# Adding the chosen experts' rows into the residual by accumulating DMAs

## The chip, the cores and the metric

The kernel runs on one Trainium2 chip, on eight cores. Cores 2b and 2b+1 hold the two halves of batch b: each computes the 1024 latent tokens of its half and reads the other half and the context. The cores exchange nothing. The metric is the device time of the slowest core in microseconds, as the median of several runs.

## What is computed

One layer of a diffusion backbone, for x (4, 2048, 2048): token mixing (retention heads and latent attention, one output projection), a residual with a LayerNorm, a mixture of 32 experts of which each token takes two, and a second residual with a LayerNorm. All in float32 outside the matmuls. What matters here is the end:

```python
mix = jnp.concatenate([ret, from_heads(att)], -1) @ w_o
h = layer_norm(DEEPNORM_ALPHA * x + mod_x[2][:, None] * mix, ln1_w, ln1_b)
y = moe(modulate(h, mod_x[3], mod_x[4]))
x_out = layer_norm(DEEPNORM_ALPHA * h + mod_x[5][:, None] * y, ln2_w, ln2_b)
```

`moe` adds, for each token, the outputs of two experts, each with its own weight. DEEPNORM_ALPHA is 2 to the power 1/4. `layer_norm` takes mean and variance over the 2048 features of a token.

## The kernel before, in words

Each core holds its 1024 tokens as eight tiles of 128 tokens, one token on each partition. After the first LayerNorm, h of tile t stands in `acc[t]` (128 x 2048 float32, 1 MB), and stays in SBUF to the end.

The experts run as a loop over NTILE = 47 tiles (`SEQ`): 32 tiles of one expert each, and 15 more for experts that have over 128 tokens. For each tile GpSimd gathers the tokens (`gather`, L507) and loads three weight blocks into a ring of five buffers (`load_static`, L483 and L485, and `load_over`, L492); most of these loads cast float32 to bfloat16 on the way, and 28 read blocks that were cast earlier (`ewc`). TensorE transposes the tokens (L1091), ScalarE and VectorE copy half of them each out of PSUM (`tokens_out`, L1424 and L2043), and TensorE multiplies by gate (L1100), up (L1106) and down (L1121). ScalarE applies Silu to the gate (`sgt`, L1432). VectorE scales each down projection by the token's weight and by the modulation (L2063) into `yt`, and GpSimd writes the rows to `y2d` in HBM (`scatter`, L514), each row at the place 2 * token + choice. So `y2d` holds, for each token, two rows of 2048 float32.

The tail comes behind the last scatter. SyncE loads `L2W` and `L2B` (L606, L607), waits until all scatters have landed (`d_y0`, `d_y1`), and loads for each tile t the first chosen expert's rows and the second's (c = 0, 1) into `yy[t % 4]`, 16 loads of 1 MB (L615). With four slots, the loads of tile t wait for VectorE's use of tile t - 4. VectorE's loop (from L2066) does for tile i:

- `yy0` (L2070): acc = ALPHA * acc + yy[.., 0]
- `yy1` (L2074): acc = acc + yy[.., 1], and the sum over the features with it
- for tile i - 1, `summed` (L1893, L1895): mean, and mean squared less the mean square, which is the variance with its sign reversed
- for tile i - 2, `inverse` (L1469, L1471): 1 / sd, and - mean / sd
- for tile i - 3, `how` and `hb` (L2087, L2089): acc * L2W, then + L2B

ScalarE's loop (from L1436) does `hosq` (L1440), the mean square of tile i, `hosd` (L1443), the square root of tile i - 1, and `ho` (L1447), which normalises tile i - 2. GpSimd stores each tile when `hb` is done (L553), and waits for the stores.

The order on each engine is written out by hand in `pool_program`, `sync_program`, `tensor_program`, `scalar_program` and `vector_program`; an engine runs its list in order, and waits on semaphores. `at(semaphore, event)` is the count at which an event has happened. `settle()` waits until the engine's own earlier instructions are done, where one reads what another wrote.

Of the kernel before, what the change touches and what calls it, by code (L numbers as in the profile page):

```python
# [8 lines left out]
F32 = mybir.dt.float32  # L9
BF16 = mybir.dt.bfloat16  # L10
U32 = mybir.dt.uint32
AF = mybir.ActivationFunctionType
# [39 lines left out]
class Count:  # L52
# [8 lines left out]
    def up(self, sem, *event, by=1):  # L61
        self.value[sem] = self.value.get(sem, 0) + by
        self.at_event[(sem,) + event] = self.value[sem]
        return by

    def at(self, sem, *event):
        if self.known is None:
            return 1
        return self.known[(sem,) + event]
# [68 lines left out]
def program(known):  # L138
# [46 lines left out]
    def tile(name, kb, shape, dt=BF16, parts=128):  # L185
        t = nc.alloc_sbuf_tensor_at(name, [parts] + list(shape), dt, offset=base + int(kb * 1024))
        width[t.name] = int(np.prod(shape))
        return t
# [160 lines left out]
    yt = [tile("yt%d" % i, kb, [2048], F32) for i, kb in enumerate((57, 105))]  # L349
    L2W = tile("L2W", 41, [2048], F32)  # L350
    L2B = tile("L2B", 49, [2048], F32)
    yy = [tile("yy%d" % i, kb, [2, 2048], F32) for i, kb in enumerate((73, 89, 139, 155))]

    st = ExitStack()
    with st:
# [30 lines left out]
        def pool_program(e):  # L386
# [161 lines left out]
            scatter(NTILE - 2)  # L548
            scatter(NTILE - 1)

            for t in range(8):
                e.wait_ge(S["dve"], at("dve", "hb", t))
                e.dma_start(out=out.ap()[t * 128:(t + 1) * 128, :], in_=acc[t][:, :]).then_inc(S["d_out"], up("d_out", "out", t, by=16))  # L553
            e.wait_ge(S["d_out"], 128)

        def sync_program(e):
            e.dma_start(out=cT[:, :], in_=cT_in.ap()).then_inc(S["d_cT"], 16)
# [47 lines left out]
            e.wait_ge(S["pe"], at("pe", "down", 4 * NTILE - 1))  # L605
            e.dma_start(out=L2W[:, :], in_=bass.AP(ln2_w, 0, [[0, 128], [1, 2048]])).then_inc(S["d_L2"], 16)  # L606
            e.dma_start(out=L2B[:, :], in_=bass.AP(ln2_b, 0, [[0, 128], [1, 2048]])).then_inc(S["d_L2"], 16)  # L607
            e.wait_ge(S["d_y0"], C.now("d_y0"))
            e.wait_ge(S["d_y1"], C.now("d_y1"))
            for t in range(8):  # L610
                for c in range(2):
                    s = "d_yy%d" % (4 * c + t % 4)
                    if t >= 4:
                        e.wait_ge(S["dve"], at("dve", "yy%d" % c, t - 4))
                    e.dma_start(out=yy[t % 4][:, c, :], in_=bass.AP(y2d, (t * 256 + c) * D, [[2 * D, 128], [1, D]])).then_inc(S[s], up(s, "y%d" % c, t, by=16))  # L615


        def tensor_program(e):
            e.wait_ge(S["dve"], at("dve", "sTb"))
# [505 lines left out]
        def scalar_program(e):  # L1125
            def a(i, *event):
                i.then_inc(S["act"], up("act", *event))
# [293 lines left out]
            def tokens_out(n):  # L1421
                e.wait_ge(S["pe"], at("pe", "xgT", n, 0))
                for kc in range(8):
                    a(e.activation(out=xgT[n % 2][:, kc, :], in_=psb[0][:, kc * 128:(kc + 1) * 128], func=AF.Identity,  # L1424
                                   scale=modsT[:, 3, kc:kc + 1], bias=modsT[:, 2, kc:kc + 1]), *(("xgT", n) if kc == 7 else ("xgTx", n, kc)))

            tokens_out(0)
            for n in range(NTILE):
                e.wait_ge(S["pe"], at("pe", "gate", n))
                if n >= 2:  # L1430
                    e.wait_ge(S["dve"], at("dve", "hid", n - 2))
                a(e.activation(out=sgt[n % 2][:, :], in_=ps[2][:, :], func=AF.Silu), "sgt", n)  # L1432
                if n + 1 < NTILE:
                    tokens_out(n + 1)

            for i in range(10):  # L1436
                if i < 8:
                    e.wait_ge(S["dve"], at("dve", "yy1", i))
                    settle()
                    a(e.activation(out=hoj[:, :], in_=acc[i][:, :], func=AF.Square, scale=D ** -0.5, accum_out=STT[:, i, 1:2]), "hosq", i)  # L1440
                if 1 <= i < 9:
                    e.wait_ge(S["dve"], at("dve", "hovar", i - 1))
                    a(e.activation(out=STT[:, i - 1, 3:4], in_=STT[:, i - 1, 4:5], func=AF.Sqrt, scale=-1.0, bias=EPSC[:, 0:1]), "hosd", i - 1)  # L1443
                if i >= 2:
                    t = i - 2
                    e.wait_ge(S["dve"], at("dve", "honmr", t))
                    a(e.activation(out=acc[t][:, :], in_=acc[t][:, :], func=AF.Identity, scale=STT[:, t, 3:4], bias=STT[:, t, 4:5]), "ho", t)  # L1447

        def vector_program(e):
            def v(i, *event):  # L1450
                i.then_inc(S["dve"], up("dve", *event))

            def settle():
                e.wait_ge(S["dve"], C.now("dve"))
# [13 lines left out]
            def inverse(s, c_mean, c_rstd, c_nmr, *event):  # L1468
                v(e.reciprocal(out=STT[:, s, c_rstd:c_rstd + 1], in_=STT[:, s, c_rstd:c_rstd + 1]), event[0] + "r", *event[1:])  # L1469
                settle()  # L1470
                v(e.scalar_tensor_tensor(out=STT[:, s, c_nmr:c_nmr + 1], in0=STT[:, s, c_mean:c_mean + 1], scalar=-1.0, in1=STT[:, s, c_rstd:c_rstd + 1], op0=ALU.mult, op1=ALU.mult), *event)  # L1471
# [419 lines left out]
            def summed(s, name, t):  # L1891

                v(e.tensor_scalar(out=STT[:, s, 2:3], in0=STT[:, s, 0:1], scalar1=1.0 / D, scalar2=None, op0=ALU.mult), name + "mean", t)  # L1893
                settle()
                v(e.scalar_tensor_tensor(out=STT[:, s, 4:5], in0=STT[:, s, 2:3], scalar=STT[:, s, 2:3], in1=STT[:, s, 1:2], op0=ALU.mult, op1=ALU.subtract), name + "var", t)  # L1895
# [167 lines left out]
                    v(e.scalar_tensor_tensor(out=yt[n % 2][:, c * 512:(c + 1) * 512], in0=ps[5 + q % 3][:, :], scalar=GSL[:, SLOT[n]:SLOT[n] + 1],  # L2063
                                             in1=G2[:, c * 512:(c + 1) * 512], op0=ALU.mult, op1=ALU.mult), "y", q)

            for i in range(11):  # L2066
                if i < 8:
                    s = "d_yy%d" % (i % 4)
                    e.wait_ge(S[s], at(s, "y0", i))
                    v(e.scalar_tensor_tensor(out=acc[i][:, :], in0=acc[i][:, :], scalar=ALPHA, in1=yy[i % 4][:, 0, :], op0=ALU.mult, op1=ALU.add), "yy0", i)  # L2070
                    s = "d_yy%d" % (4 + i % 4)
                    e.wait_ge(S[s], at(s, "y1", i))
                    settle()
                    v(e.scalar_tensor_tensor(out=acc[i][:, :], in0=acc[i][:, :], scalar=1.0, in1=yy[i % 4][:, 1, :], op0=ALU.mult, op1=ALU.add, accum_out=STT[:, i, 0:1]), "yy1", i)  # L2074
                if 1 <= i < 9:
                    e.wait_ge(S["act"], at("act", "hosq", i - 1))
                    settle()
                    summed(i - 1, "ho", i - 1)
                if 2 <= i < 10:
                    e.wait_ge(S["act"], at("act", "hosd", i - 2))  # L2080
                    inverse(i - 2, 2, 3, 4, "honmr", i - 2)
                if i >= 3:
                    t = i - 3
                    e.wait_ge(S["act"], at("act", "ho", t))
                    if t == 0:
                        e.wait_ge(S["d_L2"], 32)
                    v(e.tensor_tensor(out=acc[t][:, :], in0=acc[t][:, :], in1=L2W[:, :], op=ALU.mult), "how", t)  # L2087
                    settle()
                    v(e.tensor_tensor(out=acc[t][:, :], in0=acc[t][:, :], in1=L2B[:, :], op=ALU.add), "hb", t)  # L2089

        with nc.Block() as block:
            @block.gpsimd
# [169 lines left out]
```

## Time and profile before

| | us |
|---|---|
| median of 3 runs | 2670.93 |
| lowest and highest run | 2656.18 and 2703.33 |
| the profiled execution, its own time | 2669.39 |
| its span, first to last instruction of the slowest core (core 4) | 2667.8 |
| spans of the eight cores | 2587.9 to 2667.8 |
| busy on core 4: TensorE, VectorE, ScalarE, GpSimd | 1681.2, 1131.4, 758.4, 255.6 |

The profile is one execution, seen on the slowest core. Its times count from the first instruction. The profiled execution's own time is a little over its span. Busy times are sums over a whole engine; where in the 2668 us they lie is told by the rows further down.

### The profile page before, as it was taken

The numbers are of one execution on the slowest core, as the hardware profiler recorded it, in microseconds if no ns is written. First come the engines' busy times: TensorE is split into PE (matmuls) and PEld (weight loads), VectorE is DVE, ScalarE is ACT, GpSimd is POOL, SyncE is SP. The second block draws the span as 40 slices with busy tenths as digits, with TensorE's granted clock in tenths as the row PEclk, the third lists the DMA queues.
The fourth block names the chain that finished last, engine by engine and source line by source line (L and its number), as shares of the span: only waits on it lengthen the run. The fifth ranks groups of instructions, "written<-read, shape, count | busy, mean of one in ns | idle before, by whom it ended". The sixth has DMA issues, their size and how long they took to land.

```text
span 2667.8 us, 30028 instructions; the slowest of 8 cores (2587.9 to 2667.8 us)
## 1 busy us (share of the span) xinstructions
PE 1681.2 (63%) x9424; PEld 819.2 (31%) x9564; DVE 1131.4 (42%) x2401; ACT 758.4 (28%) x1593; POOL 255.6 (10%) x332
## 2 busy tenths in 40 slices
PE   1259977787777888889526435646664746565620
PEld 1224453334433443334223212313331323222210
DVE  4343523455546777775853212312231323122248
ACT  3413524344444555530341101111111111111113
POOL 0000000000001000000002111212211212111100
PEclk9569988899999999999757777878887878788765
DMA  8999899998899999965657999999999999999974
GB/s 216 174 184 129 146 157 114 134 119 118 123 116 164 136 148 140 148 147 134 114 147 135 232 174 167 216 177 214 228 213 173 219 186 223 166 242 177 212 289 203
DMA packets 58552, 457.15 MB, mean 171 GB/s; under 512 B 20512, under 2 KB 20512, under 8 KB 28448
## 3 DMA queue, kind: packets, MB, share of 16 engines
q0 software_dynamic: 45008, 396.20, 83.8%
q1 hardware_dynamic: 13392, 59.02, 6.6%
q8 instruction: 83, 1.36, 0.2%
q14 instruction: 69, 0.57, 0.1%
HBM read 909.48 MB, written 120.59 MB: 386 GB/s over the span
## 4 chain that ended last, share of the span: by engine, by line
PE 35%; DMA 33%; DVE 14%; issue 7%; ACT 5%; another core or an unknown queue 4%; DVEq 1%; SPq 0%; POOL 0%; ACTq 0%; POOLq 0%
DMA ring<-ewc 11%; PE ps L652 8%; DMA ring<-ew_gate 7%; PE ps L1106 5%; PE ps L1121 4%; DMA ring<-ew_down,oix 4%; PE ps L1039 3%; PE ps L1100 3%; DMA wada<-w_ada 2%; DVE rec L1825 2%; PE ps L1003 2%; PE ps L987 2%; DMA ring<-ew_up 2%; DMA wkvD<-w_own 2%
## 5 line engine op out<-in xcount | busy, mean ns | idle before, releaser
L1106 PE MATMUL ps<-ring,xgT 128*128 128x512 bf16 x752 | 231.1, 476 | 178.6 <-DMA ring<-ew_up 140.6
L1121 PE MATMUL ps<-ring,hidT 128*128 128x512 bf16 x705 | 201.2, 449 | 214.2 <-DMA ring<-ew_down 168.8
L2052 DVE TENSOR_TENSOR hid<-ps,sgt 128x512 bf16<-128x512 f32 x47 | 32.5, 691 | 633.8 <-PE ps L1106 633.8
L1424 ACT ACTIVATE xgT<-ps,modsT 128x128 bf16<-128x128 bf16 x376 | 136.2, 467 | 418.6 <-PE ps L1091 418.6
L1100 PE MATMUL ps<-ring,xgT 128*128 128x512 bf16 x751 | 189.5, 411 | 74.2 <-DMA ring<-ew_gate 46.3
L2063 DVE SCALAR_TENSOR_TENSOR yt<-ps,gsl,G 128x512 f32<-128x512 f32 x188 | 136.5, 746 | 202.6 <-PE ps L1121 198.2
L1378 ACT ACTIVATE pt<-ps 128x512 bf16<-128x512 f32 x288 | 165.4, 599 | 147.6 <-PE ps L987 123.6
L1432 ACT ACTIVATE sgt<-ps 128x512 f32<-128x512 f32 x47 | 28.1, 597 | 575.8 <-PE ps L1100 575.7
L1106 PEld LDWEIGHTS ps<-ring,xgT 128*128 128x128 bf16 x752 | 85.9, 117 | 321.4 <-issue 275.3
L1121 PEld LDWEIGHTS ps<-ring,hidT 128*128 128x128 bf16 x752 | 79.9, 112 | 320.4 <-issue 273.3
L1100 PEld LDWEIGHTS ps<-ring,xgT 128*128 128x128 bf16 x752 | 77.0, 104 | 181.7 <-issue 108.8
L652 PE MATMUL ps<-wkvD,xm_own 128*128 128x512 bf16 x499 | 123.3, 405 | 11.7 <-DMA wkvD<-w_own 9.0
L1843 DVE TENSOR_TENSOR sumd<-sumd,pt 128x512 f32<-128x512 f32 x176 | 121.8, 692 | 19.6 <-DVE sumd L1843 0.9
L986 PE MATMUL ps<-qnh,knh 128*128 128x512 bf16 x266 | 103.3, 388 | 33.3 <-DVE qnh L1808 16.5
L652 PE MATMUL ps<-wqg,xm_own 128*128 128x512 bf16 x496 | 123.0, 400 | 1.0 <-issue 0.2
L1039 PE MATMUL ps<-wo,mixT 128*128 128x512 bf16 x502 | 112.1, 384 | 5.6 <-DVE mixT L1828 5.1
L987 PE MATMUL ps<-qrT,kpeT 128*128 128x512 bf16 x279 | 109.5, 393 | 6.1 <-ACT pt L1378 3.2
L1003 PE MATMUL ps<-pt,vh 128*128 128x512 bf16 x288 | 110.7, 393 | 1.1 <-ACT pt L1378 0.8
L2043 DVE TENSOR_SCALAR xgT<-ps,modsT 128x128 bf16<-128x128 bf16 x376 | 98.5, 333 | 0.2 <-DVE gsl L2037 0.2
L1488 DVE TENSOR_TENSOR t1D<-ps,rr 128x256 f32<-128x256 f32 x64 | 27.2, 424 | 158.0 <-ACT vt L1261 90.9
L626 PE MATMUL ps<-sTb,wada 128*128 128x2 bf16 x512 | 15.7, 165 | 105.7 <-DMA wada<-w_ada 105.7
L652 PEld LDWEIGHTS ps<-wkvD,xm_own 128*128 128x128 bf16 x512 | 51.7, 104 | 72.4 <-issue 25.7
(380 smaller groups left out, 2631.4 us busy)
## 6 DMA issues: line engine op xcount, KB each, us to landing
ring<-ewc POOLq DMA_DIRECT2D x28, 2048.0 KB, 37.1
ring<-ew_up POOLq DMA_DIRECT2D x23, 2048.0 KB, 23.8
ring<-ew_down POOLq DMA_DIRECT2D x23, 2048.0 KB, 36.3
ring<-ew_gate POOLq DMA_DIRECT2D x22, 2048.0 KB, 18.7
wlate<-w_late POOLq DMA_DIRECT2D x16, 2048.0 KB, 23.2
ewc<-ew_gate POOLq DMA_DIRECT2D x10, 2048.0 KB, 38.3
ewc<-ew_up POOLq DMA_DIRECT2D x9, 2048.0 KB, 53.7
ewc<-ew_down POOLq DMA_DIRECT2D x9, 2048.0 KB, 37.0
```

Of the source, the lines that this page charges most:

```text
L652: m = e.matmul(ps[b][:, 0:n], lhsT=xm[src][:, kc, t * 128:(t + 1) * 128], rhs=w[:, kc, c0:c0 + n], start=(kc == 0), stop=(kc == 15))
L986: e.matmul(ps[b][:, :], lhsT=knh[h % 2][:, kt * 128:(kt + 1) * 128], rhs=qnh[h % 2][:, qb * 512:(qb + 1) * 512], start=True, stop=False)
L987: m = e.matmul(ps[b][:, :], lhsT=kpeT[:, kt * 128:(kt + 1) * 128], rhs=qrT[:, h, qb * 512:(qb + 1) * 512], start=False, stop=True)
L1003: m = e.matmul(ps[bO][:, :], lhsT=vh[h % 2][:, kt, :], rhs=p[:, :], start=(kt == 0), stop=(kt == 17))
L1039: m = e.matmul(ps[n % 8][:, :], lhsT=mixT[:, kc, t * 128:(t + 1) * 128], rhs=wo[cb % 2][:, kc, :], start=(kc == 0), stop=(kc == 15))
L1100: m = e.matmul(ps[2][:, :], lhsT=xgT[n % 2][:, kc, :], rhs=ring[r][:, kc, :], start=(kc == 0), stop=(kc == 15))
L1106: m = e.matmul(ps[3][:, :], lhsT=xgT[n % 2][:, kc, :], rhs=ring[r][:, kc, :], start=(kc == 0), stop=(kc == 15))
L1121: m = e.matmul(ps[5 + q % 3][:, :], lhsT=hidT[n % 2][:, fc, :], rhs=view(ring[r], fc * 2048 + nb_ * 512, [[1, 512]]), start=(fc == 0), sto ...
L1378: a(e.activation(out=PE_P[n % 8][:, :], in_=ps[E_BANK[("qk", u, kt)]][:, :], func=AF.Exp, scale=ATT_SCALE), "exp", u, kt)
L1424: a(e.activation(out=xgT[n % 2][:, kc, :], in_=psb[0][:, kc * 128:(kc + 1) * 128], func=AF.Identity, scale=modsT[:, 3, kc:kc + 1], bias=mo ...
L1843: v(e.tensor_tensor(out=s[:, :], in0=s[:, :], in1=p[:, :], op=ALU.add), "sum", u, kt)
L2063: v(e.scalar_tensor_tensor(out=yt[n % 2][:, c * 512:(c + 1) * 512], in0=ps[5 + q % 3][:, :], scalar=GSL[:, SLOT[n]:SLOT[n] + 1], in1=G2[:, ...
```

## The change

GpSimd adds the rows of `y2d` into `acc[t]` with accumulating DMAs (`accum_op=ALU.add`) in place of SyncE's loads into `yy`; the `yy` buffers and VectorE's two adding passes go. The second expert's rows of a tile are issued when the first one's have landed, and behind the first rows of the three tiles after it. ScalarE multiplies `acc` by ALPHA inside the expert loop (tiles n = 2 to 9 of the 47), since the accumulates add to what stands there. ScalarE takes the mean too, in a second pass (`homean`) ahead of `hosq`, with the scale 1/D and the accumulator, and no longer normalises. VectorE does (acc - mean) * L2W and then that times 1 / sd plus L2B, two passes. The stores go from GpSimd to SyncE. The semaphores `d_yy0` to `d_yy7` now belong to one tile each.

```diff
-    yy = [tile("yy%d" % i, kb, [2, 2048], F32) for i, kb in enumerate((73, 89, 139, 155))]
@@ pool_program
-            for t in range(8):
-                e.wait_ge(S["dve"], at("dve", "hb", t))
-                e.dma_start(out=out.ap()[t * 128:(t + 1) * 128, :], in_=acc[t][:, :]).then_inc(S["d_out"], up("d_out", "out", t, by=16))
-            e.wait_ge(S["d_out"], 128)
+            e.wait_ge(S["act"], at("act", "scaled", 7))
+            e.wait_ge(S["d_y0"], C.now("d_y0"))
+            e.wait_ge(S["d_y1"], C.now("d_y1"))
+
+            def add_rows(t, c):
+                s = "d_yy%d" % t
+                if c:
+                    e.wait_ge(S[s], at(s, "y", t, 0))
+                e.dma_start(out=acc[t][:, :], in_=bass.AP(y2d, (t * 256 + c) * D, [[2 * D, 128], [1, D]]), accum_op=ALU.add).then_inc(S[s], up(s, "y", t, c, by=16))
+
+            for t in range(11):
+                if t < 8:
+                    add_rows(t, 0)
+                if t >= 3:
+                    add_rows(t - 3, 1)
@@ sync_program
-            e.wait_ge(S["d_y0"], C.now("d_y0"))
-            e.wait_ge(S["d_y1"], C.now("d_y1"))
             for t in range(8):
-                for c in range(2):
-                    s = "d_yy%d" % (4 * c + t % 4)
-                    if t >= 4:
-                        e.wait_ge(S["dve"], at("dve", "yy%d" % c, t - 4))
-                    e.dma_start(out=yy[t % 4][:, c, :], in_=bass.AP(y2d, (t * 256 + c) * D, [[2 * D, 128], [1, D]])).then_inc(S[s], up(s, "y%d" % c, t, by=16))
-
+                e.wait_ge(S["dve"], at("dve", "hb", t))
+                e.dma_start(out=out.ap()[t * 128:(t + 1) * 128, :], in_=acc[t][:, :]).then_inc(S["d_out"], up("d_out", "out", t, by=16))
+            e.wait_ge(S["d_out"], 128)
@@ scalar_program, in the expert loop
                 if n + 1 < NTILE:
                     tokens_out(n + 1)
-
-            for i in range(10):
+                if 2 <= n < 10:
+                    a(e.activation(out=acc[n - 2][:, :], in_=acc[n - 2][:, :], func=AF.Copy, scale=ALPHA), "scaled", n - 2)
+
+            for i in range(9):
                 if i < 8:
-                    e.wait_ge(S["dve"], at("dve", "yy1", i))
+                    s = "d_yy%d" % i
+                    e.wait_ge(S[s], at(s, "y", i, 1))
+                    settle()
+                    a(e.activation(out=hoj[:, :], in_=acc[i][:, :], func=AF.Identity, scale=1.0 / D, accum_out=STT[:, i, 2:3]), "homean", i)
                     settle()
                     a(e.activation(out=hoj[:, :], in_=acc[i][:, :], func=AF.Square, scale=D ** -0.5, accum_out=STT[:, i, 1:2]), "hosq", i)
-                if 1 <= i < 9:
+                if i:
                     e.wait_ge(S["dve"], at("dve", "hovar", i - 1))
                     a(e.activation(out=STT[:, i - 1, 3:4], in_=STT[:, i - 1, 4:5], func=AF.Sqrt, scale=-1.0, bias=EPSC[:, 0:1]), "hosd", i - 1)
-                if i >= 2:
-                    t = i - 2
-                    e.wait_ge(S["dve"], at("dve", "honmr", t))
-                    a(e.activation(out=acc[t][:, :], in_=acc[t][:, :], func=AF.Identity, scale=STT[:, t, 3:4], bias=STT[:, t, 4:5]), "ho", t)
@@ vector_program
-            for i in range(11):
...
+            e.wait_ge(S["d_L2"], 32)
+            for i in range(9):
                 if i < 8:
...
+                    e.wait_ge(S["act"], at("act", "hosq", i))
+                    v(e.scalar_tensor_tensor(out=STT[:, i, 4:5], in0=STT[:, i, 2:3], scalar=STT[:, i, 2:3], in1=STT[:, i, 1:2], op0=ALU.mult, op1=ALU.subtract), "hovar", i)
+                    s = "d_yy%d" % i
+                    e.wait_ge(S[s], at(s, "y", i, 1))
+                    v(e.scalar_tensor_tensor(out=acc[i][:, :], in0=acc[i][:, :], scalar=STT[:, i, 2:3], in1=L2W[:, :], op0=ALU.subtract, op1=ALU.mult), "how", i)
+                if i:
+                    t = i - 1
+                    e.wait_ge(S["act"], at("act", "hosd", t))
+                    v(e.reciprocal(out=STT[:, t, 3:4], in_=STT[:, t, 3:4]), "hors", t)
                     settle()
...
+                    v(e.scalar_tensor_tensor(out=acc[t][:, :], in0=acc[t][:, :], scalar=STT[:, t, 3:4], in1=L2B[:, :], op0=ALU.mult, op1=ALU.add), "hb", t)
```

## Rows read from the trace of the kernel before

**Rows 1.** The list of cores: span and mean granted clock.

```profile
core 0: 2664.4 us, clock 0.831
...
core 2: 2587.9 us, clock 0.838
...
core 4: 2667.8 us, clock 0.829
```

**Rows 2.** The chain that ended last, core 4, 2550 to 2668: start, us, what.

```profile
2559.75 10.19 DMA y2d<-yt,dest
2571.38 14.04 DMA yy<-y2d
```

**Rows 3.** The timeline of the tail, core 4: start, us, engine, line, operation.

```profile
2570.06 28.98 SPq L615 DMA_DIRECT2D yy<-y2d  x16
2577.34 2.29 DVE L2070 SCALAR_TENSOR_TENSOR acc<-acc,yy 128x2048 f32<-128x2048 f32 x1 [18.36 <-DMA yy<-y2d]
...
2657.79 2.29 DVE L2089 TENSOR_TENSOR acc<-acc,L2B 128x2048 f32<-128x2048 f32 x1
2660.64 0.53 POOL L553 DMA_DIRECT2D out<-acc  x1 [4.07 <-DVE acc L2089]
```

**Rows 4.** Groups, shapes kept apart, 2540 to 2670: busy us, mean ns, idle before.

```profile
L2074 DVE SCALAR_TENSOR_TENSOR acc<-acc,yy 128x2048 f32<-128x2048 f32 x8 | 18.3, 2292 | 1.2 <-DMA yy<-y2d 0.6
L2087 DVE TENSOR_TENSOR acc<-acc,L2W 128x2048 f32<-128x2048 f32 x8 | 18.3, 2292 | 0.0
L2089 DVE TENSOR_TENSOR acc<-acc,L2B 128x2048 f32<-128x2048 f32 x8 | 18.3, 2292 | 0.8
L2070 DVE SCALAR_TENSOR_TENSOR acc<-acc,yy 128x2048 f32<-128x2048 f32 x8 | 18.3, 2287 | 19.1 <-DMA yy<-y2d 19.1
L1447 ACT ACTIVATE acc<-acc,stats 128x2048 f32<-128x2048 f32 x8 | 16.7, 2082 | 2.9 <-DVE stats L1471 2.9
L1440 ACT ACTIVATE hoj<-acc 128x2048 bf16<-128x2048 f32 x8 | 15.3, 1910 | 68.1 <-DVE acc L2074 61.7 <-DVE stats L1893 6.4
...
L1443 ACT ACTIVATE stats<-stats,epsc 128x1 f32<-128x1 f32 x8 | 2.3, 283 | 1.9 <-DVE stats L1469 1.9
...
L1895 DVE SCALAR_TENSOR_TENSOR stats<-stats 128x1 f32<-128x1 f32 x8 | 1.8, 219 | 0.9
...
L1440 ACT ACTIVATION_READ_ACCUMULATOR hoj<-acc 128x1 f32 x8 | 1.5, 186 | 0.0
...
L1469 DVE RECIPROCAL stats<-stats 128x1 f32<-128x1 f32 x8 | 1.3, 157 | 0.0
```

**Rows 5.** Stretches of core 4: length, busy by engine, PEclk, DMA share, GB/s.

```profile
2050.00:2075.00 25.00, 16.29 (x70) 7.12 (x72) 6.13 (x14) 3.02 (x9) 3.15 (x4) 0.75 1.00 190
2570.00:2580.00 10.00, 0.00 (x0) 0.00 (x0) 2.32 (x2) 0.00 (x0) 0.00 (x0) 0.50 0.88 291
2585.00:2600.00 15.00, 0.00 (x0) 0.00 (x0) 13.67 (x20) 8.96 (x9) 0.00 (x0) 0.50 1.01 415
2622.00:2650.00 28.00, 0.00 (x0) 0.00 (x0) 26.40 (x26) 12.11 (x11) 1.61 (x3) 0.50 0.27 112
```

**Rows 6.** Expert loop: timeline of ScalarE and TensorE near 2510, ScalarE's waits 1500 to 2560.

```profile
2505.27 2.90 ACT L1424 ACTIVATE xgT<-ps,modsT 128x128 bf16<-128x128 bf16 x8 [3.25 <-PE ps L1091]
...
2510.42 3.62 PE L1100 MATMUL ps<-ring,xgT 128*128 128x512 bf16 x16
...
2514.19 0.60 ACT L1432 ACTIVATE sgt<-ps 128x512 f32<-128x512 f32 x1 [6.02 <-PE ps L1100]
...
ACT sgt L1432 <- PE ps L1100: 529.5, 43, 28.0
```

**Rows 7.** DMA issues, 2560 to 2570: queue, operation, count, us to landing.

```profile
y2d<-yt,dest POOLq DMA_INDIRECT x1, 10.2
```

More of the change, by code:

```diff
@@ L2064, in vector_program @@
                                              in1=G2[:, c * 512:(c + 1) * 512], op0=ALU.mult, op1=ALU.mult), "y", q)
-            for i in range(11):
+            e.wait_ge(S["d_L2"], 32)
+            for i in range(9):
                 if i < 8:
[L2068 to L2072, printed above, removed]
-                    settle()
[L2074 to L2089, printed above, removed]
```

## The prediction

> **What bounds the kernel now.** Read the list of cores first: core 4 ends last, 2667.8 us after its start, and the cores end up to 80 us apart [rows 1]. The profiled execution took 2669.39 us against its own span of 2667.8, and the median of the three runs is 2670.93; I add my difference to that median. The change touches only what follows the last down projection, and eight passes of ScalarE inside the expert loop, so I read those two places of core 4.
>
> The chain of waits shows how the last stretch begins: the last scatter into y2d is issued at 2559.75 and the stretch waits 10.19 us for it to land; then come 14.04 us of the loads into yy, and behind these no transfer stands in the chain any more, only VectorE's passes [rows 2]. At 2570.06 SyncE issues the first load of the rows into yy; VectorE gets the first at 2577.34 and then works until the last `hb` at 2657.79 + 2.29 = 2660.08. The last store is issued at 2660.64 and the span ends at 2667.8 [rows 3]. So the tail behind the scatter is 97.7 us: 7.3 waiting for rows, 82.7 of VectorE, 7.7 for issue, store and end. That VectorE is the bound is to be seen in the groups: four passes of 2.29 us for each of eight tiles (lines 2070, 2074, 2087, 2089), 73.2 us, against 15.3 + 16.7 us of large passes on ScalarE (L1440, L1447) [rows 4]. The stretches show the DMA engines: full, at 415 GB/s, from 2585 to 2600, while rows and first stores move, but at a share of 0.27 from 2622 to 2650 [rows 5]. Once the rows are in, the transfers have nothing to do and VectorE alone sets the pace.
>
> **What goes.** The two adding passes of each tile (lines 2070 and 2074) leave VectorE: 8 x 2 x 2.29 = 36.6 us. ScalarE's normalising pass (2.08 us x 8) goes; a mean pass like `hosq` (1.91 + 0.19 = 2.10 us) comes in its place [rows 4]. VectorE keeps two large passes, now both with a per-partition scalar. Their cost I take from lines 2070 and 2074, which are the same instruction at the same shape: 2.29 us, the same as the tensor-tensor pass. Per tile VectorE then has 2 x 2.29 + 0.22 + 0.16, with the short gaps between dependent instructions about 5.1 us; ScalarE 2 x 2.10 + 0.28 and gaps, about 4.8 us. Both are half of today's 10.2 us.
>
> **Alpha on ScalarE, inside the expert loop.** Eight passes of about 2.08 us (the row of L1447, same operands), one in each of tiles 2 to 9 behind the copies of the next tile's tokens. What can it delay? Only `sgt` of the next tile, which waits for that tile's gate matmuls. These start no earlier than the token copies end, and last 3.62 us even at the fast clock and with weights at hand; in the tile shown the copies end at 2508.17 and `sgt` starts at 2514.19 [rows 6]. 2.08 fits into 3.62, so the cost is 0. Over the loop ScalarE waits 529.5 us for gate matmuls [rows 6]. If that cover failed everywhere it would be 8 x 2.08 = 16.6 us.
>
> **The stores move from GpSimd's queue to SyncE's.** Eight of them, each with 0.53 us of issue on GpSimd today [rows 3]; I leave that at the same on SyncE (it could save at most those 0.5 us, of the last store alone). SyncE has nothing else left by then: L2W and L2B are issued ahead. Each store waits for its `hb`, as before. GpSimd gets 16 accumulates in their place; its waits for alpha (long done) and for the scatters are what SyncE waited for before, so the first accumulate is issued at 2570.1. The slots of yy and SyncE's waits for them go: they hid under VectorE, no gain by themselves.
>
> **The accumulates.** Here the trace of before has no such operation. 16 of them, 1 MB each, read rows from HBM and also read acc in SBUF, and write acc. Bounds, per MB: below, a plain load at the measured 415 GB/s, 1.049 MB / 415 = 2.53 us (the read of acc would then be free). Above, the nearest software-queue rows. The casting weight loads keep the engines at a share of 1.00 while only 190 GB/s are written [rows 5]; they too read two bytes for each one written, which would make 5.5 us. The last scatter, 1 MB with other loads beside it, took 10.2 us to land [rows 7]; that is the far end. An accumulate that streams its two reads at the rate of a plain one needs 2 x 2.53 = 5.05 us. I take 5.05: it stands close to the cast loads' 5.5, which is the one row where engines read twice what they write. By the Trainium skill, "Collectives: The Full Stack", section "The bandwidth ceiling: the fold count and why AG ≠ RS ≠ AR", an addition in the DMA engine costs because of its second source read, with a measured ratio of 1.93; no row of before shows it. By that the sixteen would take 78 instead of 81 us.
>
> **The order on the queue.** It is A0 A1 A2 A3 B0 A4 B1 A5 B2 A6 B3 A7 B4 B5 B6 B7 (A the first expert's rows, B the second's). GpSimd waits for A of tile t before it issues B of tile t, but three other accumulates are then queued, 15 us of work, so this new wait leaves no hole. Queued behind it are only later accumulates. Start-up: the stretch from 2570 to 2580 moved 2.9 MB where 4.2 were possible [rows 5], so 3 us are lost. The landings without stores: B0 at 3 + 5 x 5.05 = 28 us after 2570.1, B1 at 38, B2 48, B3 59, B4 69, B5 74, B6 79, B7 at 3 + 81 = 84.
>
> **Stores beside them.** `hb` of tile t waits for `hosd`, which ScalarE takes behind both statistics of tile t+1. So the store of tile t starts some 10 us after B of tile t+1 lands: at 48, 60, 74 and 85 for the first four, shifted as each takes 2.53 us from the accumulates. Four of them fall before B7: +10 us. B7 lands at 94.
>
> **The drain.** Two statistics passes 4.2, `hovar` 0.22, `how` of tile 7 2.29, `hors` and `hb` of tile 6 2.45, `hors` and `hb` of tile 7 2.45: 11.6, with seven small gaps 12 us. Then 7.7 us for store and end as now.
>
> **Sum.** 2570.1 + 94 + 12 + 7.7 = 2683.8 against 2667.8: +16 us. 2670.9 + 16 = **2687 us**. What VectorE gives back is spent on transfers, which become the bound of the tail.
>
> **Rivals.**
>
> A, the accumulates run at the plain rate. For it: only 1 MB comes from HBM in each, and the plain loads filled the engines at 415 GB/s [rows 5]. Against: the cast loads show that a written byte can cost two. Then B0 lands at 3 + 5 x 2.53 = 16 us, its statistics are done at 20, and VectorE runs 8 x 5.1 = 41 us from there, then the last `hors` and `hb`, 2.5: 63.5, + 7.7 = 71.2 instead of 97.7. 26.5 us faster: 2644 us. In the Trainium skill, "DMA: Bandwidth & Descriptors", section "SDMA does more than copy" puts the adder inline with the data stream, which read by itself speaks for this case. The tail cannot give more: even here 53 us are out of reach.
>
> B, slower: the accumulates don't overlap their read, add and write. Three steps of 2.53 are 7.6 us each, 16 x 7.6 = 122; with 3 of start-up, some 12 of stores, 12 and 7.7 the tail is 157 us, +59: 2730. At the scatter's 10.2 us each it is 163 + 3 + 15 + 19.7 = 201, +103: 2774. It decides from about 4.0 us per MB that the kernel is slower at all (the sum above breaks even there), and from 7.4 us that it is so by over 2%. For it: the scatter's landing [rows 7], and that nothing in the trace shows such a transfer at rate. Against: the software queue ran plain and cast transfers at full share [rows 5].
>
> C, the alpha passes aren't hidden, or the tail's length doesn't matter since another core ends last. The first costs at most 16.6 us on top; the second is excluded, as all cores have the same tail and core 4 and core 0 end within 3.4 us [rows 1].
>
> **Chances.** The forecast's mechanism (3.5 to 7.4 us per MB) 0.50; A 0.22; B 0.24; C 0.04. A alone stays within 2% (53 us, about what a measurement of this kernel can tell from no change): faster by over 2% only through scatter of the runs, 0.02. Slower by over 2%: B but for its nearest end, 0.23. Same: 0.75. The range starts at A's 2644 less some scatter of the runs, 2640, and ends at 2755, inside B: about 9.0 us per MB (144 + 3 + 15 + 19.7 = 182, +84).
>
> **What would show it.** In the changed profile: the DMA share near 1.0 from 2570 on until B7 lands, with about 210 GB/s if only written bytes are counted; accumulates landing 5 us apart; VectorE waiting for them before every `how`, so busy at about half in the tail; `sgt`'s waits unchanged and eight rows of 2.08 us in the loop; stores landing from SyncE's queue. If VectorE runs 5.1 us per tile without waits, A holds. If accumulates land 7.5 us or more apart, B does. A hole in the DMA share while GpSimd waits for an A would make the order on the queue wrong; a third `hb` before B3 lands would make the store step wrong.

## The result and the profile after

The changed kernel takes 2677.2 us as the median of 18 runs, and the kernel before 2668.4 us in as many runs beside it. The ratio is 1.0039, with a 95% interval of 1.0022 to 1.0056: 0.39% or 10.4 us slower, within the 2% that count as the same, but clear of the noise of so many runs. The forecast was +16 us. Medians, here and below, are over all runs, while ratios and their intervals leave out the runs in which some cores ran slower at a lower clock, so a ratio can differ from that of the medians.

The list of cores, changed kernel: span and granted clock. Again core 4 ends last, and core 0 close behind it [rows 1].

```profile
core 0: 2657.6 us, clock 0.828
...
core 4: 2673.1 us, clock 0.826
core 5: 2628.1 us, clock 0.831
```

Spans of single cores move by some 10 us from run to run, through the 2500 us ahead of the tail. The tail itself, from the first issue of the rows to the end of the span, can be read on all eight cores of a profile. Before it is 96.7 to 100.9 us, 98.9 on the mean; after it is 108.7 to 110.9, 109.3 on the mean. The difference, 10.4 us, accounts for the whole of the measured ratio, whose interval is 5.9 to 14.9 us. I use this mean tail below, since the timed ratio of a few rounds has an interval of some ten microseconds. It comes from one profile of each kernel, so how far it repeats is not shown; the cores of one profile lie 2 to 7 us apart, and 10 in one run.

The chain that ended last, changed kernel, core 4, 2550 to 2675: start, us, what.

```profile
2554.43 9.41 DMA y2d<-yt,dest
...
2566.18 21.86 DMA acc<-y2d
...
2589.09 42.94 DMA acc<-y2d
...
2632.53 24.13 DMA acc<-y2d
...
2656.79 2.01 ACT hoj L1448 x2
...
2666.55 2.35 DVE acc L2085
```

Where VectorE's passes stood before [rows 2], three pieces of transfer now stand, 89 us in all, and only behind them 12 us of ScalarE and VectorE. The bound of the tail has moved from VectorE to the DMA engines.

The timeline of the same stretch, GpSimd's accumulates, the first statistics pass of three tiles, and the last pass of VectorE.

```profile
2564.44 3.64 POOL L558 DMA_DIRECT2D acc<-y2d  x4 [9.00 <-DMA y2d<-yt,dest]
2573.85 1.74 POOL L558 DMA_DIRECT2D acc<-y2d  x2 [5.78 <-DMA acc<-y2d]
2578.81 1.75 POOL L558 DMA_DIRECT2D acc<-y2d  x2 [3.22 <-DMA acc<-y2d]
2583.69 1.75 POOL L558 DMA_DIRECT2D acc<-y2d  x2 [3.13 <-DMA acc<-y2d]
2588.55 1.75 POOL L558 DMA_DIRECT2D acc<-y2d  x2 [3.11 <-DMA acc<-y2d]
2593.07 1.91 ACT L1448 ACTIVATE hoj<-acc 128x2048 bf16<-128x2048 f32 x1 [49.53 <-DMA acc<-y2d]
...
2602.90 1.91 ACT L1448 ACTIVATE hoj<-acc 128x2048 bf16<-128x2048 f32 x1 [5.74 <-DMA acc<-y2d]
...
2656.79 1.91 ACT L1448 ACTIVATE hoj<-acc 128x2048 bf16<-128x2048 f32 x1 [2.84 <-DMA acc<-y2d]
...
2666.55 2.35 DVE L2085 SCALAR_TENSOR_TENSOR acc<-acc,stats,L2B 128x2048 f32<-128x2048 f32 x1
```

The landings on GpSimd's queue can be read from GpSimd's own waits. They end with the landings of A0, A1, A2 and A3 (A is the first expert's rows of a tile, B the second's), the last three at 2578.81, 2583.69 and 2588.55: 4.9 us apart. ScalarE's first pass over a tile starts when its B has landed: B0 28.6 us after the first issue, B1 38.5, B7 92.4. The last `hb` ends at 2668.90, and the span 4.2 us later, at 2673.1; before, these were 7.7 us [rows 3].

Stretches, changed kernel, core 4: length, busy time of each engine, PEclk, DMA share, GB/s.

```profile
2570.00:2590.00 20.00, 0.00 (x0) 0.00 (x0) 0.00 (x0) 0.00 (x0) 6.69 (x8) 0.50 1.03 215
2590.00:2612.00 22.00, 0.00 (x0) 0.00 (x0) 7.28 (x6) 9.58 (x10) 2.03 (x3) 0.50 1.03 214
2612.00:2650.00 38.00, 0.00 (x0) 0.00 (x0) 16.15 (x15) 17.08 (x21) 1.73 (x2) 0.50 1.03 255
```

The engines are full, and carry 215 GB/s of written bytes while only accumulates run, against 415 for plain loads at a share of 1.01 [rows 5]. 1.049 MB at 215 GB/s is 4.88 us, and on all eight cores the landings of A0 to A3 are 4.9 to 5.2 us apart. There is no hole in the share, so the wait of B for A costs nothing in this order. VectorE, which was busy for 9.4 us of every 10 [rows 5], is idle for more than half.

Groups, shapes kept apart, changed kernel, core 4, 2545 to 2675: busy us, mean ns, idle before.

```profile
L2085 DVE SCALAR_TENSOR_TENSOR acc<-acc,stats,L2B 128x2048 f32<-128x2048 f32 x8 | 18.8, 2351 | 0.8
L2079 DVE SCALAR_TENSOR_TENSOR acc<-acc,stats,L2W 128x2048 f32<-128x2048 f32 x8 | 18.8, 2344 | 0.0
L1448 ACT ACTIVATE hoj<-acc 128x2048 bf16<-128x2048 f32 x8 | 15.3, 1909 | 82.1 <-DMA acc<-y2d 82.1
...
L558 POOL DMA_DIRECT2D acc<-y2d x16 | 14.1, 1087 | 63.9 <-DMA acc<-y2d 54.9 <-DMA y2d<-yt,dest 9.0
...
L2076 DVE SCALAR_TENSOR_TENSOR stats<-stats 128x1 f32<-128x1 f32 x8 | 1.8, 219 | 75.2 <-ACT hoj L1450 72.7 <-ACT stats L1453 2.5
```

Four passes of VectorE per tile [rows 4] have become two, and it waits 75.2 us for ScalarE, which waits 82.1 us for the rows.

### The profile page after: what moved, and what is told of

Same layout as the page of the kernel before. It is cut to its first block, busy times and chain, and to the rows that moved or that the text cites. A ratio compares the mean times of both kernels' runs of the same rounds, so it can differ in the third digit from the quotient of the medians.

```text
span 2673.1 us, 30097 instructions; the slowest of 8 cores (2598.3 to 2673.1 us)
## 1 busy us (share of the span) xinstructions
PE 1706.5 (64%) x9564; PEld 818.9 (31%) x9564; DVE 1094.5 (41%) x2361; ACT 772.8 (29%) x1609; POOL 266.1 (10%) x340
## 4 chain that ended last, share of the span: by engine, by line
DMA 37%; PE 35%; DVE 11%; issue 6%; ACT 5%; another core or an unknown queue 4%; POOL 0%; DVEq 0%; SPq 0%; ACTq 0%; POOLq 0%
DMA ring<-ewc 11%; PE ps L657 8%; DMA ring<-ew_gate 7%; PE ps L1111 5%; PE ps L1126 5%; DMA ring<-ew_down,oix 4%; PE ps L1044 3%; PE ps L1105 3%; DMA acc<-y2d 3%; DMA wada<-w_ada 2%; DVE rec L1831 2%; PE ps L991 2%; PE ps L1008 2%; DMA ring<-ew_up 2%
## 5 line engine op out<-in xcount | busy, mean ns | idle before, releaser
L1126 PE MATMUL ps<-ring,hidT 128*128 128x512 bf16 x752 | 223.8, 464 | 199.4 <-DMA ring<-ew_down 160.6
L1111 PE MATMUL ps<-ring,xgT 128*128 128x512 bf16 x752 | 223.6, 464 | 176.9 <-DMA ring<-ew_up 143.7
L1105 PE MATMUL ps<-ring,xgT 128*128 128x512 bf16 x752 | 190.7, 412 | 68.0 <-DMA ring<-ew_gate 47.6
L991 PE MATMUL ps<-qnh,knh 128*128 128x512 bf16 x288 | 112.3, 390 | 35.7 <-DVE qnh L1814 16.5
L631 PE MATMUL ps<-sTb,wada 128*128 128x2 bf16 x512 | 15.6, 165 | 106.4 <-DMA wada<-w_ada 106.4
```

The lines of the kernel that those rows point to most:

```text
L991: e.matmul(ps[b][:, :], lhsT=knh[h % 2][:, kt * 128:(kt + 1) * 128], rhs=qnh[h % 2][:, qb * 512:(qb + 1) * 512], start=True, stop=False)
L1105: m = e.matmul(ps[2][:, :], lhsT=xgT[n % 2][:, kc, :], rhs=ring[r][:, kc, :], start=(kc == 0), stop=(kc == 15))
L1111: m = e.matmul(ps[3][:, :], lhsT=xgT[n % 2][:, kc, :], rhs=ring[r][:, kc, :], start=(kc == 0), stop=(kc == 15))
L1126: m = e.matmul(ps[5 + q % 3][:, :], lhsT=hidT[n % 2][:, fc, :], rhs=view(ring[r], fc * 2048 + nb_ * 512, [[1, 512]]), start=(fc == 0), sto ...
```

## Experiments

Eleven kernels were run beside the kernel before, in three sets, each set on one chip. The mean tail over the eight cores is given for each; 98.9 is before, 109.3 the changed kernel.

**What an accumulate costs.** The same sixteen transfers, without the addition. `acc` is overwritten, so this kernel leaves out the residual and the first expert's rows:

```diff
-in_=bass.AP(y2d, ...), accum_op=ALU.add)
+in_=bass.AP(y2d, ...))
```

> The changed kernel with its sixteen accumulates turned into plain copies of the same rows on the same queue (acc is overwritten: the residual and the first expert's rows are left out of the sum). Theory (an accumulate costs the engines two reads): copies 2.5 to 2.7 us per MB, the DMA engines move about 400 GB/s of written bytes, tail of core 4 71 to 78 us from the first copy to the end against 108.7, so about 33 us faster than the changed kernel and 20 to 26 us faster than the kernel before; VectorE and ScalarE at about 5 us per tile become the bound. Rival (the software queue or the strided rows set the 4.87 us, not the addition): copies stay at 4.5 us or more and the tail stays above 100 us.

Measured: 2626.8 us, ratio to the kernel before 0.9917 (0.9901 to 0.9932), mean tail 76.7 us, 78.9 on core 4. Stretches of core 4, plain copies (columns as above):

```profile
2545.00:2555.00 10.00, 0.00 (x0) 0.00 (x0) 0.00 (x0) 0.00 (x0) 3.15 (x6) 0.50 1.01 328
2555.00:2565.00 10.00, 0.00 (x0) 0.00 (x0) 2.38 (x2) 4.00 (x4) 1.57 (x3) 0.50 0.98 249
2565.00:2575.00 10.00, 0.00 (x0) 0.00 (x0) 3.58 (x5) 7.57 (x8) 0.53 (x1) 0.50 1.00 374
2575.00:2585.00 10.00, 0.00 (x0) 0.00 (x0) 8.25 (x7) 6.39 (x9) 1.06 (x2) 0.50 1.01 393
```

GpSimd's issues on core 5 of the same run, whose waits end with landings:

```profile
2522.42 1.04 POOL L558 DMA_DIRECT2D acc<-y2d  x2 [1.43 <-DMA acc<-y2d]
2525.06 1.05 POOL L558 DMA_DIRECT2D acc<-y2d  x2 [1.60 <-DMA acc<-y2d]
2527.55 1.04 POOL L558 DMA_DIRECT2D acc<-y2d  x2 [1.44 <-DMA acc<-y2d]
```

With the same queue and the same rows, full engines move 249 to 393 GB/s on core 4, and the tail is 32.6 us shorter. On core 5 the copies land 2.5 to 2.6 us apart, as fast as the plain loads before, so the queue and the shape of the rows are not what makes 4.88 us. But the copies are not steady: the gaps between the first landings are 2.5 to 4.6 us over the eight cores, at a share near 1.0 all the while, and no run shows what slows them. On core 4 the expected 2.5 to 2.7 us per MB and 400 GB/s were missed, and its tail of 78.9 stands above the 71 to 78 expected (the cores lie between 73.8 and 83.4). The ratio between an accumulate and a copy is 1.93 against the best copies, and less against the others. The run bounds what free additions could give: 22 us over the kernel before.

**By bytes or by elements.** `yt` and `y2d` in bfloat16: an accumulate reads half as much from HBM, adds and writes as much as before.

```diff
-    y2d = nc.dram_tensor("y2d", [2 * NTOK, D], F32, kind="Internal")
+    y2d = nc.dram_tensor("y2d", [2 * NTOK, D], BF16, kind="Internal")
-    yt = [tile("yt%d" % i, kb, [2048], F32) for i, kb in enumerate((57, 105))]
+    yt = [tile("yt%d" % i, kb, [2048]) for i, kb in enumerate((57, 105))]
```

> The changed kernel with yt and y2d in bfloat16, so that an accumulate reads 0.5 MB from HBM and 1 MB of acc and writes 1 MB; the scatters carry half too. (The experts' rows are rounded to bfloat16.) Theory (time goes by bytes read): 3.65 us per accumulate instead of 4.87, tail about 90 us, 15 to 22 us faster than the changed kernel. Rival one (the adder takes its time per element, whatever is read): 4.9 us per accumulate, tail 106 to 109 us. Rival two (a cast beside the addition breaks the stream): over 5.5 us per accumulate, tail over 118 us.

Measured: 2608.3 us, ratio to before 0.9805 (0.9785 to 0.9824), mean tail 88.0 us. The tail is as expected, 21.3 us shorter than the changed kernel's. The whole kernel is some 52 us faster than before, so about 62 us faster than the changed one, where 15 to 22 were expected: the other 40 lie ahead of the tail, where the halved scatters had no place in the sum. Stretches of core 4 while only accumulates run, and GpSimd's issues:

```profile
2540.00:2550.00 10.00, 0.00 (x0) 0.00 (x0) 0.00 (x0) 0.00 (x0) 3.86 (x5) 0.50 1.04 280
2550.00:2560.00 10.00, 0.00 (x0) 0.00 (x0) 2.42 (x2) 4.00 (x4) 2.61 (x3) 0.50 1.06 285
```

```profile
2542.36 1.75 POOL L558 DMA_DIRECT2D acc<-y2d  x2 [2.00 <-DMA acc<-y2d]
2546.21 1.75 POOL L558 DMA_DIRECT2D acc<-y2d  x2 [2.10 <-DMA acc<-y2d]
2550.01 1.75 POOL L558 DMA_DIRECT2D acc<-y2d  x2 [2.05 <-DMA acc<-y2d]
```

Landings are 3.8 us apart, and 1.049 MB at 283 GB/s is 3.7 us; 3.65 was expected from bytes read, 4.9 from elements alone. Put as bytes read, the three kinds of transfer agree: 1 MB in 2.53 us is 415 GB/s (plain), 2 MB in 4.88 us is 430, 1.5 MB in 3.7 us is 425. Halving the source took 1.2 us off, so the whole source costs 2.4 us, and 2.5 us per MB of `acc` remain. That remainder may be the read of `acc` or the addition of its elements: both are the same in every accumulate here, and no run separates them. What is shown is the price, and that the source's part goes by its bytes. By the Trainium skill, "Collectives: The Full Stack", section "The bandwidth ceiling: the fold count and why AG ≠ RS ≠ AR", the add of a reduce-scatter is slow for its second source read and not for its arithmetic, with a measured ratio of 1.93. The ratio here agrees, 4.88 / 2.53 = 1.93, and so does the bfloat16 run, though neither excludes the other account.

**The other parts of the change, alone.** First alpha, on the kernel before:

```diff
+                if 2 <= n < 10:
+                    a(e.activation(out=acc[n - 2][:, :], in_=acc[n - 2][:, :], func=AF.Copy, scale=ALPHA), "scaled", n - 2)
-                    v(e.scalar_tensor_tensor(out=acc[i][:, :], in0=acc[i][:, :], scalar=ALPHA, in1=yy[i % 4][:, 0, :], ...
+                    v(e.scalar_tensor_tensor(out=acc[i][:, :], in0=acc[i][:, :], scalar=1.0, in1=yy[i % 4][:, 0, :], ...
```

> The kernel before with the eight alpha passes of ScalarE put into the expert loop and a factor of 1.0 in VectorE's first adding pass; nothing else. Theory (hidden behind the gate matmuls): within 0.2% of the kernel before, eight passes of 2.1 us in the loop. Rival (each delays the loop): up to 16.6 us slower, 0.6%.

Measured: ratio 0.9989 (0.9970 to 1.0007), mean tail 98.4 us. A group of ScalarE in the expert loop of this kernel (busy us, mean ns, idle before):

```profile
L1436 ACT ACTIVATE acc<-acc 128x2048 f32<-128x2048 f32 x8 | 15.6, 1945 | 0.0
```

Eight passes of 1.94 us, 15.6 in all, and no loss that can be seen: the interval ends at 1.9 us slower, so 16.6 us are excluded.

Then the stores, on the kernel before. The eight stores and the wait for them stand at the end of SyncE's list instead of GpSimd's:

```diff
@@ sync_program, behind the loads into yy (and gone from pool_program)
+            for t in range(8):
+                e.wait_ge(S["dve"], at("dve", "hb", t))
+                e.dma_start(out=out.ap()[t * 128:(t + 1) * 128, :], in_=acc[t][:, :]).then_inc(S["d_out"], up("d_out", "out", t, by=16))
+            e.wait_ge(S["d_out"], 128)
```

> The kernel before with its eight stores issued by SyncE instead of GpSimd; nothing else. Theory (the 3.5 us by which the end behind the last pass of VectorE is shorter in the changed kernel come from the queue): from the end of the last hb to the end of the span about 4.2 us instead of 7.7, tail about 94 us instead of 97.7, ratio 0.9985 to 1.0. Rival (the 3.5 us come from somewhere else, as an emptier chip at the end): tail stays at 97 to 98 us.

Measured: ratio 0.9996 (0.9975 to 1.0017), too wide for 3.5 us; the profile decides. From the last `hb` to the end of the span there are 4.24 us on the mean of the cores, against 7.83 before, and the mean tail is 95.1. The timeline of core 4, whose span is 2639.7:

```profile
2633.16 2.29 DVE L2089 TENSOR_TENSOR acc<-acc,L2B 128x2048 f32<-128x2048 f32 x1
2635.52 0.33 SPq L614 DMA_DIRECT2D out<-acc  x1
```

Last, everything but the accumulates: both rows of all tiles are loaded plainly, VectorE adds them ahead of the new final passes, and ScalarE's statistics wait for it.

```diff
+                if i < NPLAIN:
+                    for c in range(2):
+                        s = "d_yp%d" % (4 * c + i % 4)
+                        e.wait_ge(S[s], at(s, "y%d" % c, i))
...
+                        v(e.scalar_tensor_tensor(out=acc[i][:, :], in0=acc[i][:, :], scalar=1.0, in1=yy[i % 4][:, c, :], op0=ALU.mult, op1=ALU.add), "yy%d" % c, i)
```

NPLAIN is the number of tiles done in this way, 8 here; the other tiles go as in the changed kernel.

> Everything of the change but the accumulates: both rows of all eight tiles are loaded plainly and added by VectorE, alpha in the expert loop, both statistics on ScalarE, two final passes, stores on SyncE. Theory (VectorE still makes four large passes per tile; only small instructions, the queue of the stores and the order are better): tail 89 to 94 us on the mean of the cores against 98.9 before, ratio 0.997 to 0.999; the accumulates then cost 15 to 20 us in the changed kernel. Rival (the other parts bring nothing or cost, the accumulates alone are not to blame): tail 97 us or more.

Measured: ratio 0.9989 (0.9970 to 1.0008), mean tail 92.2 us. So the other parts are worth 6.7 us of tail, 3.6 of them the stores, and the accumulates cost 109.3 - 92.2 = 17.1. The timed ratio is too wide for 6.7 us, but agrees with it.

**The order on the queue.** B of a tile behind the A of one later tile, and behind none:

```diff
-            for t in range(11):
+            for t in range(9):
                 if t < 8:
                     add_rows(t, 0)
-                if t >= 3:
-                    add_rows(t - 3, 1)
+                if t >= 1:
+                    add_rows(t - 1, 1)
```

> The changed kernel with the second rows of a tile issued behind the first rows of one later tile instead of three. Theory (the 16 accumulates and the stores are bytes through full engines, their order hardly matters): DMA share stays at 1.0, tail 106 to 110 us against 109.3 on the mean of the cores, ratio to the changed kernel within 0.1%. Rival (the wait for a landing opens holes already with one accumulate in flight): 2 us or more of hole per tile, tail over 120 us.

> The changed kernel with the second rows of a tile waiting for the first rows of the same tile directly, nothing issued between. Theory: here the wait costs, since the queue runs empty from the end of an accumulate's transfer to its landing and the next issue, some 3 to 4 us per tile of which the stores fill a part: tail 118 to 130 us, DMA share 0.75 to 0.85 while only accumulates run. Rival (landing and issue are short against 4.87 us and are hidden): tail stays under 112 us.

Measured with one: ratio 1.0069 (1.0033 to 1.0104), mean tail 112.5 us; with none: 1.0174 (1.0127 to 1.0221), mean tail 135.4. Stretches of the first (core 0) and of the second (core 4):

```profile
2560.00:2570.00 10.00, 0.00 (x0) 0.00 (x0) 0.00 (x0) 4.00 (x4) 0.93 (x2) 0.50 1.04 215
...
2600.00:2630.00 30.00, 0.00 (x0) 0.00 (x0) 13.10 (x12) 10.37 (x13) 2.72 (x4) 0.50 1.04 262
```

```profile
2570.00:2600.00 30.00, 0.00 (x0) 0.00 (x0) 9.66 (x8) 8.92 (x10) 3.49 (x4) 0.50 0.83 193
2600.00:2650.00 50.00, 0.00 (x0) 0.00 (x0) 15.51 (x14) 13.37 (x18) 5.26 (x6) 0.50 0.83 196
```

With none between, GpSimd's issues on core 4:

```profile
2557.66 1.74 POOL L558 DMA_DIRECT2D acc<-y2d  x2 [12.10 <-DMA acc<-y2d]
2571.09 1.74 POOL L558 DMA_DIRECT2D acc<-y2d  x2 [11.70 <-DMA acc<-y2d]
2587.37 1.75 POOL L558 DMA_DIRECT2D acc<-y2d  x2 [14.54 <-DMA acc<-y2d]
```

With nothing between A and B the engines stand at a share of 0.83, and the tail is 35.4 us longer, 4.4 us per tile: that is the price of waiting for a landing with an empty queue. It is more than the 118 to 130 us of tail that I expected, and the issues show why. Two accumulates take 13.4 us from 2557.66 to 2571.09, where 2 x 4.88 = 9.8 would do: a hole of nearly 4 us, as expected. With a store beside them they take 16.3 us, that is 2.5 for the store and a hole of 4 as before: the stores don't fill the holes.

With one accumulate between, the share is full and no hole opens. Still the tail is 3.2 us longer, which I did not expect ("hardly matters"). The tiles finish earlier there: on core 0 the fifth `hb` ends 10 us ahead of B7's landing, against 3 us in the changed kernel, so one more store (2.5 us) would run ahead of the last accumulate instead of in the idle drain behind it. This fits most of the size but was not tried by itself.

**Two sums.** If the tail is the longer of two sums, transfers and VectorE, only some of the tiles should be accumulated. Two tiles make 70 against 68 us. NPLAIN = 6, and GpSimd starts its four accumulates when the plain rows of tile 0 have landed:

```diff
+            e.wait_ge(S["d_yp4"], at("d_yp4", "y1", 0))
+            for c in range(2):
+                for t in range(NPLAIN, 8):
+                    add_rows(t, c)
```

> Only the last two tiles (6 and 7) get their rows by accumulating DMAs, issued when the first tile's rows have landed; tiles 0 to 5 load both rows plainly and VectorE adds them; the rest (statistics on ScalarE, two final passes, stores on SyncE) is that of the changed kernel. Theory (the tail is the longer of two sums: transfers 8 x 7.6 + 2 x 4.7 = 70 us, VectorE 6 x 9.7 + 2 x 5.1 = 68 us; the change put all on the first): tail 80 to 86 us, 13 to 18 us faster than the kernel before (0.5 to 0.7%) and 24 us faster than the changed one. Rival (accumulates and plain loads in flight together slow each other, or the first tile comes late): tail 92 us or more, no gain over the kernel before.

Measured: ratio 1.0003 (0.9964 to 1.0041), mean tail 95.4 us: the rival's outcome. What VectorE waited for in the tail of core 4 (total, times, longest):

```profile
DVE acc L2092 <- DMA yy<-y2d: 30.8, 7, 16.6
```

16.6 are the wait for the first rows; the other 14.2 us are waits for the rows of later tiles, at full engines. The accumulates for the last tiles had been let ahead of the plain rows that VectorE needed next. So the start was moved to the landing of tile 3:

```diff
-            e.wait_ge(S["d_yp4"], at("d_yp4", "y1", 0))
+            e.wait_ge(S["d_yp7"], at("d_yp7", "y1", 3))
```

> The kernel with two accumulated tiles (6 and 7), whose accumulates now start when the plain rows of tile 3 have landed instead of tile 0. Theory (in the run before, the accumulates took the engines while VectorE waited for the plain rows of tiles 2 to 4, some 14 us; behind tile 3 four tiles of work lie ready): VectorE waits under 3 us once it has begun, tail 80 to 86 us, 0.4 to 0.7% faster than the kernel before. Rival (the two sums never overlap well, stores and accumulates then hold up tiles 4 and 5): tail 90 us or more.

```profile
DVE acc L2092 <- DMA yy<-y2d: 19.3, 4, 16.5
```

Measured: 2655.0 us against 2664.6 in this set, ratio 0.9951 (0.9921 to 0.9980), mean tail 83.0 us, waits behind the first 2.8 us. This version is 0.5% faster than the kernel before with float32 rows throughout, and its tail is 26.3 us shorter than the changed kernel's; 83.0 is within the 80 to 86 that the two sums gave.

**With bfloat16 rows.** The same with four tiles accumulated (NPLAIN = 4, start behind tile 0), and with none:

> As the kernel with two accumulated tiles, but with yt, y2d and yy in bfloat16 and four tiles (4 to 7) by accumulates: transfers 8 x 5.0 + 4 x 4.9 = 60 us, VectorE 4 x 9.7 + 4 x 5.1 = 59 us. Theory (same two sums, bytes read halved): tail 70 to 77 us, 45 to 55 us faster than the kernel before with what the halved scatters give back in the expert loop. Rival (the gain of bfloat16 rows lies in the loop alone, and the tail is bound by something else): tail 85 us or more, no faster than the bfloat16 run with all tiles accumulated.

> As the run without accumulates, with yt, y2d and yy in bfloat16. Theory (the bfloat16 rows give two things: in the expert loop the scatters move half, worth some 27 us by the runs so far, and in the tail the rows arrive sooner, which VectorE's four passes per tile hide): tail 86 to 92 us, 30 to 38 us faster than the kernel before. Rival (the loop gives nothing and the gain of the first bfloat16 run lay in the accumulates alone): within 0.5% of the kernel before.

Measured with four: ratio 0.9778 (0.9721 to 0.9834), mean tail 70.3 us, the fastest of all relative to the kernel before. With none: ratio 0.9844 (0.9808 to 0.9880), mean tail 89.1. Both tails are as expected. The gains of the whole kernels, some 59 and 41 us, are larger than the 45 to 55 and 30 to 38 expected, but the intervals (44 to 74 and 32 to 51 us) cover these. Of the 41 us (1.56% of 2664.6) of the run with none, 9.8 lie in the tail and some 32 ahead of it. VectorE's passes that write `yt` take 0.75 us in either type, so the gain does not come from them; that it comes from scatters with half the bytes on full engines fits, but was not tried by itself.

## Why the prediction came out

**The forecast of +16 us, measured +10.4.** The mechanism was right: the transfers took the place of VectorE as the bound of the tail, and no loss elsewhere can be seen. One term of the sum was wrong, the end behind the last pass, and two smaller misses cancel in part. By its steps on core 4:

- *The accumulates*, taken at 5.05 us per MB between 2.53 and 10.2: 4.88, which takes 2.7 us off the sum. The value came from two reads at the rate of a plain one. The price and the bfloat16 rows fit that; that the second part is the read and not the addition is not shown.
- *Start-up and order on the queue*, 3 us lost and no hole: B0 landed at 28.6 against 28, B1 at 38.5 against 38; the loss is 28.6 - 5 x 4.88 = 4.2 us, 1.2 more than forecast, which by chance hides part of the 2.7 above. That the order leaves no hole is shown by the share of 1.03, and that it could have by the run with none between, whose tail is 35 us longer.
- *Stores beside them*, +10 us: B7 landed at 92.4 (94 forecast); 92.4 - 4.2 - 16 x 4.88 = 10.1 us, four stores of 2.53.
- *The drain*, 12 us: 2656.79 to 2668.90 is 12.1.
- *Store and end*, 7.7 "as now": 4.2. This is the step that missed. I allowed 0.5 us at most for the change of queue, from the duration of an issue. The stores alone on SyncE give the same 4.24 on the kernel before, so the queue is the cause, and not the emptier chip. Together with the 1.6 us at B7 these 3.5 us make the 5 us by which core 4's tail (108.7) is shorter than the forecast 113.7.
- *The baseline*: I worked on core 4, whose tail before was 97.7; the mean of the cores is 98.9, which takes a further 1.2 us off the difference of the tails. After the change the mean stands 0.6 above core 4. So 16 - 5.0 - 1.2 + 0.6 gives the 10.4 of the mean tails.
- *Alpha in the expert loop*, 0: the run with alpha alone allows at most 1.9 us. A pass took 1.94 us, not 2.08.
- *What goes*: the passes with a per-partition scalar in the new final step take 2.35 us, not 2.29; 16 of them make 1 us, beside the path but for the last three.

**The rivals.** A (plain rate, -26.5 us) did not happen, but its size was about right: copies without the addition gave -22 us, though they were slower than A's 2.53 us per MB on most cores. B's price (7.6 us per MB, nothing overlapped) is excluded by 4.88. C's first half, alpha not hidden, is excluded by its own run; for the second, core 4 ended last before and after. The break-even at 4.06 us per MB had the end at 7.7 on both sides; with 4.2 behind the change alone it lies at 4.3, still under 4.88.

## What to carry to other kernels

An accumulating DMA moves work from a vector engine to the DMA engines, here at up to twice the price of the load that it replaces (4.88 against 2.53 us per MB): count both its reads, add the stores that share the engines, and compare that sum with what the vector engine is relieved of. Where both sums are of a size, split the tiles between the two ways, and let the accumulates start only behind the loads that the vector engine needs next. A wait of one accumulate for the landing of another opened no hole with one or three others queued between them, and one of about 4 us with none.

## What the runs showed of the hardware

- Last stores issued from SyncE end the kernel 3.6 us sooner than from GpSimd: 4.24 against 7.83 us from the last pass to the end of the span, with stores that land in 3.9 and 4.1 us of their issue. Most of the difference thus lies behind the landing, and no row says on what it is spent.
- Counted in bytes read on both sides, accumulates and plain loads run at nearly the same rate on full engines: 430, 425 and 415 GB/s for float32 rows, bfloat16 rows and plain.
- A share of 1.0 does not fix the rate: plain copies issued from GpSimd moved between 249 and 393 GB/s at a share of 0.98 to 1.01 on one core. No run shows why.
- Stores did not fill the holes that a wait for a landing left: two accumulates took 13.4 us without a store beside them and 16.3 with one.
- An accumulate of 128 rows takes GpSimd 0.86 us to issue, against 0.53 for a plain copy or a store of the same shape.
- A scalar_tensor_tensor of 128x2048 float32 with its scalar from SBUF took 2.35 us; with a constant 2.29.
